# Key-value projection with an h tile of its own, and forget-gate bias tiles made in the next block's down projection

## The edit

The key-value projection reads a tile hkv, in the space that fb takes later, and the feed-forward block before it writes its h there. The next block's h goes to the usual h tile in slots 3 to 6 of the key-value stage, one pair of tiles in each. The key norms move back: the first two pairs are rooted in slots 4 and 6 (the second in a buffer of its own, two tiles of sq), the third behind the gate and up products of the next feed-forward block. The transposes of the last value pair come after that block's first two slots. The stage kvpost is gone: abs, exp and log run behind the block's gate and up products, and the transposes, sums and bias tiles are put between slots 1 to 4 of its down projection, three heads in a slot, in four PSUM banks in place of two; the down projection's wait for these banks comes two pairs of output tiles later. The bodies of the moved instructions are otherwise as in kvpost.

```diff
-             ("stats",), ("normed",), ("kv",), ("norm", R_FFN1 + KT, False), ("kvpost",), ("ffn", 6, R_MIX + KT),
+             ("stats",), ("normed",), ("kv", R_FFN1 + KT), ("normed",), ("ffn", 6, R_MIX + KT),
...
-        fz = at("fz", 0, [P, 3, SEQ])
-        fln = at("fln", 4 * K, [P, TT, P])
-        fdn = at("fdn", 5 * K, [P, TT, 12])
+        fz = at("fz", 84 * K, [P, 3, SEQ])
+        fln = at("fln", 44 * K, [P, TT, P])
+        fdn = at("fdn", 45 * K, [P, TT, 12])
+        hkv = at("hkv", 58 * K, [P, KT, 2 * SEQ], F32R)
...
+                    if arg[0] == 6:
+
+                        pe.wait_ge(acc_free, n.e - 1)
+                        turn_rows(sq[:, 4:6, :], 2)
+                        qk_norm()
+
...
+                    def gate_rows(heads):
+
+                        for hh in heads:
+                            b = 4 + hh % 4
+                            fill(b)
+                            col = [fln[:, t, P - 12 + hh:P - 11 + hh].to_broadcast([P, P]) for t in range(TT)]
+                            mm(ps[:, b, 0:SEQ], col[0], cst[:, C_PRE:C_PRE + SEQ], start=True, stop=False)
+                            mm(ps[:, b, P:SEQ], col[1], pre, start=False, stop=True).then_inc(filled[b], 1)
...
                             pe.wait_ge(act_lo, FT // 2 * (n.f + 1))
-                            for b in range(4, 8):
-                                if n.fill[b]:
-                                    pe.wait_ge(drained[b], n.fill[b])
                             for nt in range(0, KT, 2):
+                                for b in range(4, 8):
+                                    if nt == 4 and n.fill[b]:
+                                        pe.wait_ge(drained[b], n.fill[b])
...
+                                if arg[0] == 6 and (s, kk) == (1, 1):
+                                    gate_logs()
                         last.then_inc(slot_done, 1)
+                        if arg[0] == 6 and 1 <= s <= 4:
+                            if s == 1:
+                                gate_totals()
+                            gate_rows(range(3 * s - 3, 3 * s))
...
-                    duo(n.g, n.e, h, h_in, 6)
+                    duo(n.g, n.e, hkv, h_in, 6)
...
-
-                        hooks = {3: between}
-                        if s == 2:
-                            hooks = {0: qk_norm, 5: qk_norm}
-                        elif s == 3:
-                            hooks = {4: qk_norm}
-                        slot(n.g + s, n.g + s, n.e + s, n.e + s, h, nts=(1,) if s == 6 else (0, 1), hooks=hooks)
-                    pe.wait_ge(acc_free, e0 + 6)
-                    turn_rows(sq[:, 4:6, :], 2)
+                            if s in (3, 5):
+                                qk_norm(qn if s == 3 else sq[:, 6:8, :])
+
+                        slot(n.g + s, n.g + s, n.e + s, n.e + s, hkv, nts=(1,) if s == 6 else (0, 1), hooks={3: between})
...
+                    if arg[0] == 6:
+                        act_e.wait_ge(fz_ready, 1)
+                        fn(fz[:, 1, :], fz[:, 0, :], ACT.Abs).then_inc(fz_log, 1)
+                        act_e.wait_ge(fz_log, 1)
+                        fn(fz[:, 1, :], fz[:, 1, :], ACT.Exp, scale=-1.0).then_inc(fz_log, 1)
+                        act_e.wait_ge(fz_log, 2)
+                        load_log()
+                        fn(fz[:, 1, :], fz[:, 1, :], ACT.Ln, bias=one[:, 0:1]).then_inc(fz_log, 1)
+                        rows_out(fv[:, :, 4 * P:6 * P], ps[:, 6, :].rearrange("p (t n) -> p t n", t=TT))
+                        qk_roots()
...
+                        if arg[0] == 6 and s == 1:
+                            rows_out(fln[:, :, :].rearrange("p t n -> p (t n)"), ps[:, 6, 0:SEQ])
+                            n.use(5)
+                            for hh in range(12):
+                                n.use(4 + hh % 4)
...
+                                    norm_pair(j, arg[1], dst=hkv if arg[0] == 5 else h)
...
-                        if s in (1, 2, 3):
+                        if s == 4:
                             qk_roots()
                         if s in (4, 5):
                             v = 2 * P * (s - 4)
                             rows_out(fv[:, :, v:v + 2 * P], ps[:, 6, :].rearrange("p (t n) -> p t n", t=TT))
+                        if s == 6:
+                            qk_roots(sq[:, 6:8, :])
                         copy_out(n.g + s, n.c + s, n.e + s, n.e + s, only=1 if s == 6 else None)
                         guard[(n.c + s) % 2] = (acc_free, n.e + s + 1)
-                        if s < 3:
-                            qk_squares(fk[:, 2 * s:2 * s + 2, :], (acc_free, n.e + s + 1))
-                    rows_out(fv[:, :, 4 * P:6 * P], ps[:, 6, :].rearrange("p (t n) -> p t n", t=TT))
+                        if s == 1:
+                            qk_squares(fk[:, 0:2, :], (acc_free, n.e + 1))
+                        elif s == 2:
+                            qk_squares(fk[:, 2:4, :], (acc_free, n.e + 2), sq[:, 6:8, :], 1)
+                        elif s == 5:
+                            qk_squares(fk[:, 4:6, :], (acc_free, n.e + 3), free=1)
+                        if s >= 3:
+                            norm_pair(s - 3, arg[0], n.x - 4)
...
+                    if arg[0] == 6:
+                        dve.wait_ge(fz_log, 3)
+                        v.tensor_tensor(fz[:, 2, :], fz[:, 2, :], fz[:, 1, :], ALU.subtract).then_inc(fl_ready, 1)
+                        n.use(6)
+                        qk_norm(fk[:, 4:6, :], gain(1, R_FK))
...
+                        if arg[0] == 6 and 2 <= s <= 5:
+                            if s == 2:
+                                n.use(6)
+                                n.use(5)
+                                dve.wait_ge(filled[5], n.fill[5])
+                                v.tensor_copy(fdn[:, :, :].rearrange("p t n -> p (t n)"), ps[:, 5, 0:24]).then_inc(drained[5], 1)
+                                dve.wait_ge(drained[5], n.fill[5])
+                                dve.wait_ge(hcst_in, 32)
+                            gate_rows(range(3 * s - 6, 3 * s - 3))
...
-                        if s in (1, 2, 3):
-                            qk_norm(fk[:, 2 * s - 2:2 * s, :], gain(1, R_FK))
+                        if s == 4:
+                            qk_norm(fk[:, 0:2, :], gain(1, R_FK))
+                        elif s == 6:
+                            qk_norm(fk[:, 2:4, :], gain(1, R_FK), sq[:, 6:8, :])
...
-                    n.use(6)
+                            dve.wait_ge(acc_free, e + 1)
+                            v.tensor_scalar(fz[:, 0, :], fz[:, 0, :], gain(1, R_FB), None, ALU.add).then_inc(fz_ready, 1)
+                            dve.wait_ge(fz_ready, 1)
+                            link(v.tensor_scalar(fz[:, 2, :], fz[:, 0, :], 0.0, None, ALU.min))
+                        if s >= 3:
+                            norm_pair(s - 3, arg[0])
```

More of the change, by code:

```diff
@@ L641, in turn_rows, with qk_norm @@
                 last.then_inc(filled[6], 1)
-            def qk_norm():
+            def qk_norm(src=qn):
                 n.q += 1
@@ L646, in qk_norm @@
                 fill(7)
-                mm(ps[:, 7, :], blk, qn[:, :, :].rearrange("p a n -> p (a n)"), start=True, stop=True).then_inc(filled[7], 1)
+                mm(ps[:, 7, :], blk, src[:, :, :].rearrange("p a n -> p (a n)"), start=True, stop=True).then_inc(filled[7], 1)
             def unit_steps(units, L, PT, queries, keys, values, ready):
@@ L768, in _, with gate_logs, gate_totals @@
                         turn_rows(vm[:, 1], 2)
+                    if arg[0] == 6:
+                        pe.wait_ge(acc_free, n.e - 1)
+                        turn_rows(sq[:, 4:6, :], 2)
+                        qk_norm()
+                    def gate_logs():
+                        pe.wait_ge(fl_ready, 1)
+                        fill(6)
+                        for t in range(TT):
+                            last = nc.tensor.transpose(ps[:, 6, t * P:(t + 1) * P], fz[:, 2, t * P:(t + 1) * P], ident)
+                        last.then_inc(filled[6], 1)
+                    def gate_totals():
+                        pe.wait_ge(drained[6], n.fill[6])
+                        fill(5)
+                        f12 = slice(P - 12, P)
+                        mm(ps[:, 5, 0:12], pre, fln[:, 0, f12], start=True, stop=True)
+                        mm(ps[:, 5, 12:24], one, fln[:, 0, f12], start=True, stop=False)
+                        mm(ps[:, 5, 12:24], pre, fln[:, 1, f12], start=False, stop=True).then_inc(filled[5], 1)
+                    def gate_rows(heads):
[5 more added lines that the diff above has]
+                            mm(ps[:, b, P:SEQ], col[1], pre, start=False, stop=True).then_inc(filled[b], 1)
                     def pair(i, j):
@@ L1140, in qk_norm, with qk_squares, qk_roots @@
                 qk_roots()
-            def qk_squares(src, ready):
+            def qk_squares(src, ready, dst=qn, free=0):
                 act_e.wait_ge(*ready)
```

(27 more changed lines are left out.)

## What the kernel has to compute

```python
x = x + 0.5 * swiglu_2(rms_norm_2(x, ffn2_norm[l]), ffn2_w_gate[l], ffn2_w_up[l], ffn2_w_down[l])
if l == N_A_LAYERS - 1:
    kvf = rms_norm_2(x, kv_norm) @ w_kv                      # 1024 -> 768 keys, 768 values, 12 gate logits
    k_sh = rms_norm_2(split_heads(kvf[..., :MAIN_WIDTH], FOX_HEADS), fox_k_gain)
    v_sh = split_heads(kvf[..., MAIN_WIDTH:2 * MAIN_WIDTH], FOX_HEADS)
    log_f = jax.nn.log_sigmoid(kvf[..., 2 * MAIN_WIDTH:] + fox_f_bias)
    cum_log_f = jnp.cumsum(log_f.transpose(0, 2, 1), axis=-1)
...
# next layer: first its feed-forward block, then
logits = logits + cum_log_f[:, :, start:end, None] - cum_log_f[:, :, None, :end]
```

## Where the time went without the edit

| | us |
| --- | --- |
| median of three runs | 2490.49 (2485.95 to 2492.55) |
| profiled execution, its own time | 2485.95 |
| span of the profiled execution | 2484.2 |
| TensorE busy in the span | 2367.3 (95%) |
| VectorE busy | 1753.8 (71%) |
| ScalarE busy | 1402.3 (56%) |

### One profiled run, no edit

One profiled execution on the slowest core, in us unless ns is written; L12 is line 12 of the kernel. 1 busy time (PEld: TensorE's weight loads), 2 busy tenths in 40 slices (PEclk: granted clock), 3 DMA queues, 4 the chain that ended last, 5 costly groups with the idle time before them and its releaser, 6 DMA issues.

```text
span 2484.2 us, 35662 instructions
## 1 busy us (share of the span) xinstructions
PE 2367.3 (95%) x13952; PEld 2028.2 (82%) x13952; DVE 1753.8 (71%) x1989; ACT 1402.3 (56%) x1696; POOL 71.2 (3%) x101
## 2 busy tenths in 40 slices
PE   7999999999999999999998999899999799978999
PEld 6888877888888887788887888777887688855887
DVE  6776887787577578878756766676765577565773
ACT  6564556565465455656645546656655465565652
POOL 3000202000000011000000000000000000000000
PEclk9999999999999999999999999999999899988999
DMA  6555545555555554446554554224555355522553
GB/s 215 192 186 182 184 149 154 171 182 188 185 188 189 189 181 145 147 158 198 186 187 153 186 186 153 84 72 155 186 186 167 103 187 186 186 85 68 188 187 133
DMA packets 344288, 410.30 MB, mean 165 GB/s; under 512 B 7680, under 2 KB 291526, under 8 KB 344176
## 3 DMA queue, kind: packets, MB, share of 16 engines
q1 hardware_dynamic: 339952, 399.30, 48.4%
q0 software_dynamic: 4000, 9.37, 1.6%
q10 hardware_dynamic: 224, 0.07, 0.0%
HBM read 407.51 MB, written 1.20 MB: 165 GB/s over the span
## 4 chain that ended last, share of the span: by engine, by line
PE 74%; DVE 14%; ACT 7%; issue 4%; DMA 1%; SPq 0%; ACTq 0%; DVEq 0%
PE ps L538 44%; PE ps L541 22%; DVE wlo L1567 3%; ACT whi L1086 2%; DVE negm L1654 2%; DVE Lmix L1649 1%; ACT accT L1122 1%; DVE accT L1576 1%; DVE Lmix L1680 1%; PE ps L879 1%; PE ps L881 1%; PE ps L880 1%; ACT Lmix L1172 1%; DMA raw<-in_w_mem_kv 1%; PE ps L565 1%
## 5 line engine op out<-in xcount | busy, mean ns | idle before, releaser
L538 PE MATMUL ps<-h,whi 128*128 128x512 f32 x3896 | 1243.1, 400 | 6.5 <-DVE h L1590 6.5
L1567 DVE TENSOR_TENSOR wlo<-raw,whi 128x2048 fp32r<-128x2048 f32 x377 | 862.5, 2289 | 316.9 <-ACT whi L1086 316.3
L541 PEld LDWEIGHTS ps<-h,wlo 128*128 128x128 f32 x3896 | 735.9, 189 | 178.6
L1086 ACT ACTIVATE whi<-raw 128x2048 fp32r<-128x2048 f32 x377 | 721.0, 1914 | 239.8 <-DMA raw<-in_ffn_w_down 166.4
L541 PE MATMUL ps<-h,wlo 128*128 128x256 f32 x3896 | 775.7, 280 | 0.0
L538 PEld LDWEIGHTS ps<-h,whi 128*128 128x128 f32 x3896 | 596.4, 189 | 22.3 <-issue 20.9
L538 PE MATMUL ps<-act,whi 128*128 128x512 f32 x1408 | 441.8, 395 | 0.0
L1122 ACT ACTIVATE accT<-ps 128x512 f32<-128x512 f32 x263 | 156.0, 593 | 396.4 <-PE ps L541 395.9
L541 PEld LDWEIGHTS ps<-act,wlo 128*128 128x128 f32 x1408 | 264.5, 188 | 62.7
L1576 DVE TENSOR_TENSOR accT<-ps,accT 128x512 f32<-128x512 f32 x219 | 151.2, 691 | 195.5 <-ACT accT L1122 193.5
L541 PE MATMUL ps<-act,wlo 128*128 128x256 f32 x1408 | 281.0, 281 | 0.0
(11 more groups left out here) (327 smaller groups left out, 2088.2 us busy)
## 6 DMA issues: line engine op xcount, KB each, us to landing
raw<-in_ffn_w_gate SPq DMA_DIRECT2D x88, 1024.0 KB, 5.2
raw<-in_ffn_w_up SPq DMA_DIRECT2D x88, 1024.0 KB, 5.2
raw<-in_ffn_w_down SPq DMA_DIRECT2D x88, 1024.0 KB, 5.0
raw<-in_w_in SPq DMA_DIRECT2D x30, 1024.0 KB, 5.5
raw<-in_w_gate SPq DMA_DIRECT2D x24, 1024.0 KB, 5.1
raw<-in_w_in_a SPq DMA_DIRECT2D x13, 1024.0 KB, 5.1
raw<-in_w_branch SPq DMA_DIRECT2D x12, 1024.0 KB, 5.0
raw<-in_w_o SPq DMA_DIRECT2D x8, 1024.0 KB, 4.9
```

Source lines behind the costliest of these rows:

```text
L538: mm(dst, whi[:, r, col:col + P], rhs, start=first, stop=False, skip_group_check=True)
L541: return mm(dst[:, 0:SEQ], wlo[:, r, col:col + P], rhs[:, 0:SEQ], start=False, stop=last, skip_group_check=True)
L1086: fn(whi[:, gr % RING, :], raw[:, gr % RING, :], ACT.Copy).then_inc(hi_done, 1)
L1567: v.tensor_tensor(wlo[:, gr % RING, :], raw[:, gr % RING, :], whi[:, gr % RING, :].bitcast(F32), ALU.subtract)\
```

## Expected

TensorE was taken to set the pace in both stretches without working throughout. Recovering 11 us in the key-value stage and 12 in the gap, less 4 of new waits, gave 19 us saved: 2471.5 us, between 2463 and 2482.

## Timing with the edit

The edit saved 0.83% of the run time.

The changed kernel takes 2468.41 us (median of four runs, 2468.0 to 2472.47) against 2490.69 us: the ratio is 0.9917, with a 95% interval of 0.9902 to 0.9932, 22.3 us by the medians. The spans of the two profiled executions are 2466.2 and 2484.2 us, 18.0 us apart; the profiled execution of the kernel before was the fastest of its four. In a second set of runs the changed kernel took 2471.55 us against 2486.53, 15.0 us less (ratio 0.9932, 0.9918 to 0.9945), so the saving is some 15 to 22 us.

The account below looks back on a forecast made before the run.

Parts of the forecast that it names:

- The key-value stage's loss: In the 52.1 us key-value stage about 11 us are lost, 5.3 waiting for key squares; late key norms recover most.
- The gap: Between the key-value stage and the next product on h: 23.7 us less 11.4 of moved work, about 12 removed.
- New waits: At the feed-forward block's second slot and for the logs in the down projection: 4 us together given back.
- The sum: Whole kernel: 11 + 12 - 4 = 19 us saved, from 2490.5 to 2471.5 us.
- The way to a slower kernel: Key-value and bias-tile slots: weights held back in eleven slots lose 41 us against 23 saved, 2508 us; slower 0.02.

## Looking back

### Why the prediction was right

The change was forecast to save 19 us, to 2471.5 us; the kernel takes 2468.41 us, 22.3 us less by the medians (15.0 in a second set of runs) and 18.4 us less between the first key-value product and the first product of the forgetting-attention stage (16.6 in a second profiled execution). The main cause is that TensorE no longer stands behind the log chain and the h writes. Between the end of the stage's last transposes and the feed-forward block's first product 23.7 us passed, 9.1 of them in one wait for the logs and the 5.2 us after it at a granted clock of 0.50 (1.2 GHz); now nothing lies between the last key-value product and that first product. What TensorE did there takes 8.3 us in the down projection when nothing holds it. With the log chain and the bias tiles alone put back ahead of the block, a gap of 25 us returns and the time between the marks rises by 9.4 us (7.5 against the second execution); with h alone shared again, TensorE waits 7.5 us for it and the time rises by 7.4 us (5.5). Both moves are needed for the gap to close, and together, with the key norms left early, they save 15.0 of the 18.4 us.

- **The key-value stage's loss, taken as 11 us that late key norms recover.** Right for the stage. It fell from 52.1 to 40.6 us, with 0.9 us of transposes and a key sum moved out of it: 10.6 us. With the late key norms alone in the kernel before, the stage falls to 40.3 us too, and with all of the change but the late key norms it takes 51.6 us; so they make this saving and h of its own does not. But alone they shorten the whole by only 7.5 us, since their second root, in slot 6, delays the gate logits and the gap grows from 23.7 to 27.0 us.

- **The gap, taken as 23.7 us less 11.4 of moved work, about 12.** The direction was right, the moved work over-priced. A bias tile was taken as 0.78 us, from a stretch in which VectorE emptied two banks in turn, and the small products as 2 us; in the down projection three tiles take 1.9 us. In the changed kernel with the key norms put back early, where TensorE waits for nothing there, the moved work is 0.14 us for the transposes, 0.59 for the sums, and 1.96 for the first three tiles, and each three after them take 1.88 (read in the changed kernel): 8.3 us, so the gap was worth 15.4 us.

- **New waits, taken as 4 us: one at the feed-forward block's second slot, one for the logs in the down projection.** The two places were right, the size was not: 2.2 us at the second slot and 4.5 us at the logs (from the log transposes to the end of the third tile 10.0 us, against 5.6 where nothing holds TensorE), 6.7 us in all. At the logs the wait itself was 2.5 us; the sums and the first tiles then ran slowly, in part at a granted clock of 0.50. What holds TensorE there is the third key root, 3.9 us that stand ahead of the copy of the logs in ScalarE's queue: with that root put behind the copy, and VectorE's multiplication by it put later too, the stretch takes 5.6 us and the kernel 2465.25 us against 2471.55 for the changed kernel beside it. Two thirds of such a root are table loads (two of 1.28 us). The Trainium skill (ScalarE: Activation LUTs, What ACT_TABLE_LOAD costs) gives about 1283 ns for a load and adds a drain of about 1380 ns for every switch to a different set. The trace agrees on the load, but shows no such drain: the load at 2073.70 us starts 0.02 us after the log before it has ended, and the exp behind the load starts 1.29 us after the load's own start.

- **The sum.** 10.6 + 15.4 - 6.7 = 19.3 us, against 18.4 between the marks. Most of the remaining 0.9 us is in the products directly behind a moved one: the product behind the key sum takes 0.86 us to the next start in place of 0.47, and those behind the transposes and behind each three tiles 0.55. Two errors of about 3 us, the over-priced work and the under-priced waits, cancelled in the forecast; that its number came so near is in part luck.

- **The way to a slower kernel: eleven slots held back because ScalarE and VectorE, with more in their queues, prepare the weights late.** It did not come: no wait of TensorE for weights appears between the marks, in the stage or in the slots with bias tiles.

The parts do not add in the changed kernel. Late key norms alone save 7.5 us, h of its own and the moved tiles without them 15.0, together 22.5; the changed kernel saves 18.4 (16.6 in the second execution). Putting the key norms back early costs only 3.4 us (1.5 against the second) although the stage grows by 11 us, and by the medians, 2470.85 us against 2468.41 and 2471.55, it is not shown that the late key norms gain anything in the changed kernel as it stands. An expectation of 8 us for that step was wrong: it counted one wait that goes with the late roots, and not the wait for the logs with the slow work behind it. With the third root behind the copy of the logs the saving is 23.0 us, close to the sum of the parts.

### What to carry to other kernels

When a stage's tail is a chain over three engines followed by work that only a later stage needs, put the next stage's input ahead of it in a tile of its own and spread the work over slots of a product that does not wait for it; check by putting each move back alone, since one may be worth little without the other. A chain that is moved out of TensorE's way still stands in another engine's queue: look for what TensorE needs next behind it, and put that first. Price moved work by its pace where it will run, not by its pace in the stretch that it leaves.

### What the runs showed of the hardware

A wait can cost more than its length. After the 2.5 us wait for the logs the granted clock was 0.50 for 2.7 us and three bias tiles took 3.3 us in place of 1.9; after the 7.5 us wait for a shared h it was 0.50 for 5.2 us, in which TensorE started 16 matmuls, where the stretch from 2082.06 to 2087.80 us in the changed kernel has 36 in 5.7 us at full clock. Not every wait does: after the 2.0 us wait at the feed-forward block's second slot the granted clock was 1.00 from the first product on.

A table load of ScalarE took 1.28 us, and the log or exp behind it started 0.01 us after the load's end. A root made of a log and an exp, with a load ahead of each, took 3.9 us, of which 2.6 were loads.
